# One 4 MB transfer of a relative position bias, cut into eight over four blocks of a recurrent layer

## What was changed

The DMA into `bias_blk` is issued as eight DMAs of four heads (512 KB) each, on the same queue: two in each of blocks 1 to 4, ahead of the first and of the fourth of a block's six gate steps. The cache loads' successor on GpSimd waits for all eight.

```diff
+BIAS_PARTS = 8
...
-        pool.wait_ge(S["blk_out"], 16)
+        pool.wait_ge(S["blk_out"], 16 * BIAS_PARTS)
...
+        def bias_part(i, part):
+
+            n = 2 * (i - 1) + part
+            if not 0 <= n < BIAS_PARTS:
+                return
+            if n == 0:
+                act.wait_ge(S["bias_out"], 16)
+            heads = NH // BIAS_PARTS
+            act.dma_start(bias_blk[n * heads:(n + 1) * heads, :, :],
+                          bass.AP(bias_row.tensor, n * heads * BW + OWN - 1, [[BW, heads], [-1, OWN], [1, 2 * OWN]])).then_inc(S["blk_out"], 16)
...
             for s in range(6):
+                if s % 3 == 0:
+                    bias_part(i, s // 3)
                 gates(i, s // 2, s % 2)
...
-            if i == 1:
-                act.wait_ge(S["bias_out"], 16)
-                act.dma_start(bias_blk[:, :, :], bass.AP(bias_row.tensor, OWN - 1, [[BW, NH], [-1, OWN], [1, 2 * OWN]])).then_inc(S["blk_out"], 16)
```

## What the kernel has to compute

```python
xn = rmsnorm(x, g_pre)
u, gate = jnp.split(xn @ w_in, 2, axis=-1)
...
r = jax.nn.sigmoid(jnp.einsum('btnc,ncd->btnd', ub, w_r).reshape(B, T, LRU_WIDTH) + b_r)
i = jax.nn.sigmoid(jnp.einsum('btnc,ncd->btnd', ub, w_i).reshape(B, T, LRU_WIDTH) + b_i)
...
_, h = lax.associative_scan(lru_combine, (a, bterm), axis=1)
y = h.astype(x.dtype) * jax.nn.silu(gate)
...
s = jnp.einsum('...qhgd,...khd->...hgqk', q, k).astype(jnp.float32) * (1.0 / math.sqrt(HEAD_DIM))
s = s + rel_bias(dist, table)
```

## The kernel as it stood

| | |
|---|---|
| time, median of 3 runs | 1070.78 us (1070.75 to 1071.56) |
| profiled execution, span of the slowest core (core 0) | 1075.6 us |
| spans of the 8 cores | 1048.1 to 1075.6 us |
| TensorE busy | 962.3 us, 89% of the span |
| VectorE, GpSimd, ScalarE busy | 694.2, 523.3, 419.9 us |
| chain that ended last, by engine | PE 61%, POOL 13%, DVE 10%, DMA 8%, issue 4%, ACT 2% |
| quarter of weights, issue to landing, median | 3.0 us |

### One profiled run, no edit

The page is one execution under the profiler, slowest core; times in us unless marked ns, Lnnn a source line. Parts: engine busy times, 40 slices in busy tenths (PEclk is TensorE's granted clock), DMA queues, the critical chain, the costliest instruction groups (busy, mean ns, idle before and its releaser), DMA issues.

```text
span 1075.6 us, 16120 instructions; the slowest of 8 cores (1048.1 to 1075.6 us)
## 1 busy us (share of the span) xinstructions
PE 962.3 (89%) x6612; PEld 932.4 (87%) x6612; DVE 694.2 (65%) x938; ACT 419.9 (39%) x639; POOL 523.3 (49%) x369
## 2 busy tenths in 40 slices
PE   4889999967999999999999965999699999999991
PEld 4889999957999999999999855999599888989991
DVE  5977186354195392681953979364986777887772
ACT  5710422401422404214224070364464665665650
POOL 3957378346477495594775956000512342422001
PEclk9969999988999999999999998999899999999996
DMA  9512113384122132131221383996159866465645
GB/s 250 176 47 70 59 60 90 67 144 111 60 69 88 41 90 68 55 94 59 69 89 40 79 246 139 116 305 219 67 171 266 243 222 229 177 222 206 206 138 40
DMA packets 45925, 139.43 MB, mean 130 GB/s; under 512 B 4819, under 2 KB 14236, under 8 KB 36508
## 3 DMA queue, kind: packets, MB, share of 16 engines
q1 hardware_dynamic: 35376, 123.79, 37.8%
q0 software_dynamic: 1840, 6.85, 3.7%
q10 hardware_dynamic: 8636, 7.76, 3.5%
HBM read 134.82 MB, written 7.76 MB: 133 GB/s over the span
## 4 chain that ended last, share of the span: by engine, by line
PE 61%; POOL 13%; DVE 10%; DMA 8%; issue 4%; ACT 2%; SPq 0%; ACTq 0%; DVEq 0%; POOLq 0%
PE ps L492 27%; PE ps L526 14%; PE ps L479 8%; PE ps L519 7%; POOL qsp L344 7%; DMA wraw<-in_w_b 4%; DMA raw<-in_w_a 3%; POOL qsp L342 3%; POOL gw L344 2%; DVE wsp L1064 2%; DMA xland<-in_x_t 1%; PE ps L626 1%; PE ps L607 1%; POOL gw L342 1%; PE ps L454 1%
## 5 line engine op out<-in xcount | busy, mean ns | idle before, releaser
L492 PE MATMUL ps<-xh,qsp 128*128 128x342 f32 (+1 forms) x2048 | 396.6, 317 | 52.3 <-POOL qsp L344 30.7
L492 PEld LDWEIGHTS ps<-xh,qsp 128*128 128x128 f32 x2048 | 338.0, 194 | 55.9 <-issue 26.2
L492 PE MATMUL ps<-xl,qsp 128*128 128x342 f32 (+1 forms) x1024 | 239.8, 316 | 0.0
L344 POOL TENSOR_TENSOR qsp<-raw,qsp 128x512 fp32r<-128x512 f32 x128 | 232.3, 1815 | 10.7
L342 POOL TENSOR_SCALAR qsp<-raw 128x512 fp32r<-128x512 f32 x128 | 115.9, 905 | 193.6 <-PE ps L492 156.7
L1064 DVE TENSOR_TENSOR wsp<-wraw,wsp 128x2048 fp32r<-128x2048 f32 x69 | 160.8, 2330 | 57.5 <-ACT wsp L735 57.1
L492 PEld LDWEIGHTS ps<-xl,qsp 128*128 128x128 f32 x1024 | 182.4, 194 | 0.0
L519 PE MATMUL ps<-yh,wsp 128*128 128x258 f32 x768 | 149.6, 293 | 25.1 <-DVE yl L1124 9.7
L735 ACT ACTIVATE wsp<-wraw 128x2048 fp32r<-128x2048 f32 x67 | 128.2, 1914 | 110.4 <-PE ps L526 49.4
L519 PEld LDWEIGHTS ps<-yh,wsp 128*128 128x128 f32 x768 | 125.3, 197 | 28.9 <-DVE yl L1124 12.3
L526 PE MATMUL ps<-xq,wsp 128*128 128x260 f32 x1024 | 133.0, 288 | 0.0
(11 more groups left out here) (181 smaller groups left out, 992.0 us busy)
## 6 DMA issues: line engine op xcount, KB each, us to landing
wraw<-in_w_b SPq DMA_DIRECT2D x72, 1024.0 KB, 6.8
raw<-in_w_a SPq DMA_DIRECT2D x125, 256.0 KB, 3.0
xland<-in_x_t SPq DMA_DIRECT2D x16, 513.0 KB, 15.6
raw<-in_w_ri SPq DMA_DIRECT2D x16, 256.0 KB, 3.2
bias_blk<-bias_row ACTq DMA_DIRECT2D x1, 4096.0 KB, 42.1
biasb<-bias_blk POOLq DMA_DIRECT2D x4, 1024.0 KB, 11.4
x<-in_x_t POOLq DMA_DIRECT2D x1, 2064.0 KB, 32.8
y_t<-gs ACTq DMA_DIRECT2D x14, 129.0 KB, 3.2
```

What stands on the lines that cost most here:

```text
L344: pool.tensor_tensor(lo, w, hi.bitcast(F32), ALU.subtract).then_inc(S["w_split"], 1)
L492: op = pe.matmul(ps[:, bank + g, 0:c.stop - c.start], qsp[:, RANK[x] % NQ, wp, k % QK, :], (xh, xl)[xp][:, k, c], start=(k == 0 and n == 0 ...
```

## Measured

New time over old: 0.9844, so faster.

| | before | after |
|---|---|---|
| time, median of 4 runs each | 1071.16 us (1070.75 to 1071.56) | 1055.72 us (1055.08 to 1056.45) |
| ratio after / before | | 0.9844, 95% interval 0.9818 to 0.987 |
| profiled execution, slowest core | core 0, 1075.6 us | core 5, 1053.7 us |
| spans of the 8 cores | 1048.1 to 1075.6 us | 1041.7 to 1053.7 us |
| share of DMA in the chain that ended last | 8% | 3% |

The change took 15.4 us off, where 14.9 us were forecast. Some executions take longer, at a lower granted clock on the cores of one die (cores 0 to 3 or 4 to 7); the ratios leave them out, and where a profiled execution was one of them, only the cores of the other die are read. Lines move by one or more: L492 is L493 after, L342 and L344 are L343 and L345, and the store of `y_t` is L774.

What follows compares the result with a forecast made beforehand. GpSimd's weight splitting was taken to set the pace in the dense stretch, with weight loads late beside the 4 MB transfer. 15.9 us regained less 0.5 and 0.5 gives 14.9 off 1070.8: 1055.9 us, range 1051.5 to 1059.5.

Steps and rivals of the forecast that it cites:

- Cause: Block 2's stretch: the 4 MB transfer, 42.1 us to land, coincides with 15.9 us lost; two weight loads stand in the chain.
- Size of the term: Block 2's stretch takes 88.1 us against 72.2 for the one after it; the difference, 15.9 us, comes back.
- The clock: Stretch opening behind the two late loads: 66 products take 11.72 us against 10.21 elsewhere, a lower clock after idle time.
- Costs taken off: 0.5 us for eight issues on the scalar engine, 0.5 us for weight loads delayed by pieces in four blocks.
- Pieces put where GpSimd has idle time: Two pieces per block within the 46 us of wide products and gates; loads a few microseconds late there are mostly hidden.
- The way to the other side: Each piece holds up a quarter 5.3 us; eight stalls, 42 us, less 15.9 regained: 1097 us; chance of slower 0.03.

## Looking back

### Why the prediction was right, and which of its steps were not

**Cause: right, and incomplete.** The prediction said that 15.9 us of block 2 were lost to the 4 MB transfer, beside whose 42 us two weight loads came late, and would come back. They did: that block fell from 88.1 to 70.65 us on core 0, its two late loads left the chain, and the kernel fell from 1071.2 to 1055.7 us. The main cause of the outcome is that no transfer as long as the 4 MB stands beside the weight loads any more. Shown from both sides: with block 1's store left out and the 4 MB DMA where it was, a load of 22.7 us stayed in the chain of one core and the kernel kept 0.996 of its time; with two DMAs of 2 MB in blocks 1 and 3 it had 0.986, against 0.984 with the eight pieces. The Trainium skill, "DMA: Bandwidth & Descriptors", section "Issuing engines are not separate DMA queues", says that DMAs of different engines run on the same 16 DMA engines and interleave. The trace agrees: the loads were on the sync queue, the transfer on the scalar one, and loads of 3.0 us became loads of 9.2 to 20.1.

What it left out is the scalar queue itself. Behind the 4 MB stood block 1's own store of results, which landed 28.4 us after its issue on core 5 and was the last wait on four of the eight cores, and its two issues took the scalar engine 22.3 us on core 0, against 4.45 in the changed kernel. Both ended with the same transfer as the late loads, so one account of the 15.9 us was enough for the sum; that the sum could do without them was luck. Leaving only the store out was worth 0.4%.

**Size of the term: a little small.** The 15.9 us came from one block against the one behind it, 88.1 less 72.2. But TensorE ran the 66 products that open the first in 10.22 us and those that open the second in 11.72, so the second was 1.5 us too long to compare with. In the changed kernel a block that opens with 10.21 us takes 70.65, and the loss on core 0 was 17.4 us. From the start of block 1 (95 us) to that of block 4 (326 us before, 307 after), the loss was 17.2 to 17.5 us on cores 0, 1 and 5 and 6.2 to 13.1 on the others. The 17.5 us did not come back whole in the time of the slowest core, as 15.4 was measured; on the profiled executions core 5 fell by 17.5 us and core 0 by 27.9, of which 17.4 lie in these blocks, 2.1 ahead of them and 8.4 behind. What other cores and the later stages took of it was not tested, so that 14.9 and 15.4 lie so close is in part luck.

**The clock: wrong in its reason.** The prediction put the 11.72 us for 66 products down to a lower clock after the idle time. The clock was lower: on core 0 before, 0.86 in those 11.72 us (a mean between the two levels of 1.2 and 2.4 GHz) against 1.00 in the 10.22 us at 166. But in the kernel after, with TensorE busy for 22.6 of the 24.9 us ahead at a granted clock of 1.00, the same products take 11.74 us at 235, at 0.85, and again 11.74 at 307, while those at 164 take 10.21. So this row alone does not tie the lower clock to the idle time. Two others show a lower clock where TensorE waited: on core 0 before, the clock was 0.84 from 211.9 to 254.3 us, in the stretch with the late loads, against 1.00 from 141.2 to 166.2; and on core 5 the products behind the wait took 12.79 us at 0.78. The sum did not use the clock.

**Costs taken off, 0.5 us for the issues and 0.5 us for delayed loads: none seen.** On core 0 of the kernel after, blocks with two pieces take 70.65 or 72.17 us, and blocks without a piece 70.67 (93.44 to 164.11) or 72.18 (449.74 to 521.92). The issues took 0.6 to 0.7 us each. Weight loads in the blocks with pieces landed in at most 8.8 us on any core, and GpSimd's longest wait for one was 3.8 us; the block it fell in, on core 2 from 307.32 us, took 72.16 us all the same.

**Pieces put where GpSimd has idle time, so that late loads are hidden: not needed for pieces of 512 KB.** The same pairs of pieces at the head of the dense stretch gave 0.986 of the time before, as good as the change. And the wide stretch does not hide everything: the whole 4 MB, moved there, held up one or two loads a core so that GpSimd waited over 20 us in all, cost 4 to 7 us, and gave 0.993. It did hide GpSimd's waits of 8 to 13 us beside each 2 MB half, which were tried at this place only. The runs fit one account: what counts is how much is under way at once, against the lead that the three buffers for loaded quarters and the four for split ones give. The lead itself was not varied.

**The way to the other side, each piece holding a quarter of weights up for its full 5.3 us, for 1097 us: did not happen.** The longest wait of GpSimd for a load was the 3.8 us above. A slower kernel was near, though, by a way the prediction did not see. With the eight pieces issued back to back at the old place the time rose to 1.015 of before, and with all eight within block 1's gates it stayed at 0.998. In both the loads took at most 9.6 and 10.4 us; the scalar engine was held in the issues, in the first kernel 48.4 us for seven of them. So cutting alone is a loss here, moving alone brings about half, and spreading over blocks is what brought all of it: with 1 MB or less issued at a time, or one DMA of 2 MB, the store's two issues took 4.5 us, as in blocks without a transfer.

### What to carry to other kernels

A large transfer that nobody needs soon should be spread, so that the loads beside each part still come within their lead, and so that the part has landed before the same engine issues again. Cutting it without spreading can be worse than leaving it whole, as it was here (1.015 of the time before): the issuing engine is held, and if it also computes, its work is late. When a chain of waits differs from core to core, read two or three of them: a second wait that ends at the same moment is seen only there.

### What the runs showed of the hardware

- A DMA's issue by the scalar engine took 0.6 to 0.7 us for 512 KB, 2 MB or 4 MB when no earlier part was under way on its queue. For 512 KB behind other pieces it took 1.9 to 3.1 us for the second of a row and up to 11.3 us for a later one (core 6, eight back to back). The same section of the Trainium skill's "DMA: Bandwidth & Descriptors" calls the time to initiate a DMA "usually small relative to the DMA itself". That holds for the first kind, 0.64 us against 42.1 for the 4 MB; in the second, seven pieces took 48.4 us to issue, more than the 42.1 us in which one DMA moved all 4 MB, so here the measurement decides.
- Loads of 256 KB beside one DMA of 4 MB on the other queue took up to 20.1 us on core 0, 22.7 on core 1 of the kernel without block 1's store, and 23.9 on core 4 with that DMA moved to the wide stretch; beside the same bytes as DMAs of 512 KB back to back, at most 9.6 us; beside one of 2 MB, up to 18.2. The traffic alone does not account for it: from 211 to 252 us core 6 moved 155 GB/s beside the one DMA and 134 GB/s beside the eight. What in the DMA path does this was not tried.
- The cores do not lose alike: with one program, the same 4 MB landed in 42.1 us on core 0 and in 30.1 us on core 7. Which cores lose most decides the time, as the slowest counts.
